# Finer interleaving of MLP pieces with mixer steps in a four-layer encoder trunk, with casts and a mask moved

**Profiler page.** The page is one execution under the profiler, slowest core; times in us unless marked ns, Lnnn a source line. Parts: engine busy times, 40 slices in busy tenths (PEclk is TensorE's granted clock), DMA queues, the critical chain, the costliest instruction groups (busy, mean ns, idle before and its releaser), DMA issues.

```text
span 3766.7 us, 59722 instructions; the slowest of 8 cores (3719.3 to 3766.7 us)
## 1 busy us (share of the span) xinstructions
PE 3212.2 (85%) x17968; PEld 1528.2 (41%) x17968; DVE 1822.5 (48%) x4408; ACT 1419.8 (38%) x2399; POOL 90.2 (2%) x184
## 2 busy tenths in 40 slices
PE   3598989898989898989888878888897888879798
PEld 1243434343434443444344344443444444444443
DVE  3434444444444444444355455554656565565651
ACT  2223333323232323232453443534535354444531
POOL 0000000000000000000000000000000000000000
PEclk9799999999999999999999999999999999999999
DMA  7699676879585867676745757548575463646443
GB/s 145 168 214 238 189 191 180 212 184 223 166 208 162 218 179 207 173 206 188 232 150 162 212 152 215 166 143 222 163 195 180 133 216 113 225 146 209 139 146 123
DMA packets 223715, 686.44 MB, mean 182 GB/s; under 512 B 56688, under 2 KB 82544, under 8 KB 220784
## 3 DMA queue, kind: packets, MB, share of 16 engines
q1 hardware_dynamic: 212496, 589.80, 49.3%
q0 software_dynamic: 10912, 92.81, 15.7%
HBM read 695.55 MB, written 140.59 MB: 222 GB/s over the span
## 4 chain that ended last, share of the span: by engine, by line
PE 66%; DMA 14%; ACT 7%; issue 6%; DVE 6%; DVEq 0%; SPq 0%; ACTq 0%; POOL 0%; POOLq 0%
PE PS L663 38%; PE PS L690 21%; DMA h_kept<-h 5%; DMA h<-h_kept 4%; ACT U L904 3%; DVE U L1089 3%; ACT hs L837 2%; PE PS L778 2%; PE PS L698 2%; PE PS L799 2%; DMA h<-x 2%; ACT junk L810 1%; DMA w_half<-mslot 1%; DMA mslot<-w 1%; DMA U<-wsT 1%
## 5 line engine op out<-in xcount | busy, mean ns | idle before, releaser
L663 PE MATMUL PS<-hnM,mslot 128*128 128x512 bf16 x4608 | 1075.5, 389 | 12.6 <-DMA mslot<-w_half 10.7
L690 PE MATMUL PS<-mslot,hidT 128*128 128x512 bf16 x4608 | 1056.3, 380 | 3.5 <-DMA mslot<-w 3.5
L663 PEld LDWEIGHTS PS<-hnM,mslot 128*128 128x128 bf16 x4608 | 455.1, 100 | 558.1 <-issue 63.2
L690 PEld LDWEIGHTS PS<-mslot,hidT 128*128 128x128 bf16 x4608 | 444.9, 98 | 507.7 <-issue 13.7
L1089 DVE TENSOR_TENSOR U<-PS,U 128x512 f32<-128x512 f32 (+3 forms) x1024 | 453.4, 485 | 230.4 <-PE PS L778 179.9
L860 ACT ACTIVATE rtmp<-PS 128x512 bf16<-128x512 f32 x576 | 342.7, 595 | 522.6 <-PE PS L663 501.8
L904 ACT ACTIVATE U<-U 128x512 bf16<-128x512 f32 x640 | 400.7, 630 | 340.4 <-DVE U L1089 326.0
L1026 DVE TENSOR_TENSOR hidT<-rtmp 128x512 bf16<-128x512 bf16 x576 | 236.0, 422 | 339.1 <-ACT rtmp L860 335.1
L663 PE MATMUL PS<-xslot,actT 128*128 128x512 bf16 x1472 | 336.8, 384 | 24.5 <-DMA xslot<-w 19.0
L799 PE MATMUL PS<-U 128*128 128x65 bf16 x2560 | 181.4, 194 | 205.9 <-ACT U L904 170.2
L810 ACT ACTIVATE junk<-PS 128x512 bf16<-128x512 f32 (+1 forms) x216 | 159.5, 738 | 519.6 <-PE PS L690 297.9
(11 more groups left out here) (67 smaller groups left out, 1934.8 us busy)
## 6 DMA issues: line engine op xcount, KB each, us to landing
mslot<-w_half SPq DMA_DIRECT2D x544, 512.0 KB, 5.4
xslot<-w_half SPq DMA_DIRECT2D x212, 512.0 KB, 6.1
w_half<-w POOLq DMA_DIRECT2D x132, 512.0 KB, 7.7
U<-rb SPq DMA_DIRECT2D x64, 640.0 KB, 5.5
h_kept<-h SPq DMA_DIRECT2D x56, 512.0 KB, 12.4
h<-h_kept SPq DMA_DIRECT2D x56, 512.0 KB, 10.1
mslot<-w POOLq DMA_DIRECT2D x32, 512.0 KB, 11.2
w_half<-mslot SPq DMA_DIRECT2D x32, 512.0 KB, 13.3
```

What stands on the lines that cost most here:

```text
L663: i = pe.matmul(out, lhsT=lhs(kc), rhs=rhs(kc), start=(kc == 0), stop=(kc == 7))
L690: i = pe.matmul(bank(b), lhsT=hidT[:, j, tcol(t)], rhs=w[:, jj % 4, :], start=(j == 0), stop=(j == 31))
```

**Starting point.**

| | before |
|---|---|
| timed runs | 3782.75, 3809.78, 4086.59 us (median 3809.78) |
| profiled execution, its own time | 3768.3 us |
| its span (slowest core, core 4) | 3766.7 us |
| spans of the eight cores | 3719.3 to 3766.7 us |
| granted clock of TensorE, by core | 0.966 to 0.972 |
| TensorE busy | 3212.2 us (85%) |
| VectorE, ScalarE busy | 1822.5 us (48%), 1419.8 us (38%) |
| DMA | 686.44 MB, mean 182 GB/s |
| chain that ended last | PE 66%, DMA 14%, ACT 7%, issue 6%, DVE 6% |
| median from issue to landing: h stored, h loaded, DRAM-to-DRAM cast | 12.4, 10.1, 7.7 us |

**Reference program.**

```python
def rms_norm(x, g):                      # float32
    return x * rsqrt(mean(x * x) + 1e-6) * g

def gmlp_spatial_gating(h, w_in, ln_g, ln_b, w_s, b_s, w_out):
    u, v = split(gelu(h @ w_in), 2)      # 1024 + 1024
    v = layer_norm(v, ln_g, ln_b)        # per block of 128 frames and group of 128 channels:
    gate = einsum('gij,bnjgd->bnigd', masked(w_s), v) + b_s
    return (u * gate) @ w_out

def chunk_band_attention(h, w_q, rel_table, w_o, k_band, v_band, valid):
    # 16 heads of 64; chunks of 64 frames attend to their own and the 8 chunks before
    s = q @ k_band * 0.125 + relative_bias(rel_table)
    return softmax(s) @ v_band @ w_o

def sq_relu_mlp(h, w_up, w_down):        # 1024 -> 4096 -> 1024
    return square(relu(h @ w_up)) @ w_down

for layer in range(4):                   # layers 0, 1: gMLP; layers 2, 3: attention
    if layer == 2: k_band, v_band, valid = shared_kv_band(h, kv_norm_g, w_k, w_v)
    m = mixer(rms_norm(h, g[0]))
    h = h + rms_norm(m, g[1])
    h = h + rms_norm(sq_relu_mlp(rms_norm(h, g[2])), g[3])
```

**Patch.**

- An `up` or `down` piece is issued on TensorE as four steps of two matmuls (`up2`, `down2`), a quarter of a time unit apart, so that mixer steps fall between quarters. The steps `up` and `down` remain for the other engines, 0.76 behind the first quarter. A slab of `down` is reckoned to its own quarters.
- S runs three steps ahead of V in place of two.
- The casts of a slot are spread over 15 to 63 in place of 0.5 to 63.5.
- In the opening, VectorE's clearing of a corner of wsT (the mask) stands at the first `ln` in place of `ws`; 8 of layer 0's 32 MLP slabs are cast from DRAM to DRAM at the steps `gmul` and `out` of the opening and then loaded as bfloat16, in place of a casting load and a store in slot 0.

```diff
@@ -56,6 +56,7 @@
     return out
 
 
+DIRECT = 24
 CASTS = [44, 44, 58, 72, 88, 99, 110, 122, 133, 145, 152, 159, 167, 176]
 SLABS = {s: i for i, s in enumerate(stored_slabs())}
 
@@ -64,15 +65,16 @@
 
     out = []
     for j in range(32):
-        out.append((j, ("up", k, j)))
-        out.append((j + 1.05, ("sqr", k, j)))
+        out += [(j + 0.25 * q, ("up2", k, j, q)) for q in range(4)]
+        out += [(j + 0.76, ("up", k, j)), (j + 1.05, ("sqr", k, j))]
     for hf in range(2):
         for s in range(4):
             for t in range(4):
                 at = 32 + 16 * hf + 4 * s + t
-                out.append((at, ("down", k, hf, s, t)))
+                out += [(at + 0.25 * q, ("down2", k, hf, s, t, q)) for q in range(4)]
+                out.append((at + 0.76, ("down", k, hf, s, t)))
                 if s == 3:
-                    out.append((at + 0.1, ("fsq", k, hf, t)))
+                    out.append((at + 0.8, ("fsq", k, hf, t)))
     return out
 
 
@@ -165,7 +167,7 @@
     x += [(("q", k, 0), 0.2)]
     if l == 2:
         x.append((("k", k, 0), 0.6))
-    x += [(("S", k, 0), 0.3), (("S", k, 1), 0.3)]
+    x += [(("S", k, 0), 0.3), (("S", k, 1), 0.3), (("S", k, 2), 0.3)]
     if l == 2:
         x.append((("stk", k, 0), 0.0))
     for n in range(80):
@@ -174,8 +176,8 @@
             x.append((("q", k, p + 1), 0.3))
             if l == 2:
                 x.append((("k", k, p + 1), 0.3))
-        if n + 2 < 80:
-            x.append((("S", k, n + 2), 0.7 if n % 5 else 0.9))
+        if n + 3 < 80:
+            x.append((("S", k, n + 3), 0.7 if n % 5 else 0.9))
         x.append((("V", k, n), 0.2))
         if n % 5 == 4:
             x.append((("N", k, n // 5), 0.1))
@@ -199,10 +201,10 @@
 def slabs_of(step):
 
     kind, k = step[0], step[1] if len(step) > 1 else None
-    if kind == "up":
+    if kind == "up2":
         return "m", k, [step[2] // 2]
-    if kind == "down":
-        return "m", k, [16 + step[2] * 8 + 2 * step[3] + i for i in range(2)]
+    if kind == "down2":
+        return "m", k, [16 + step[2] * 8 + 2 * step[3] + step[5] // 2]
     names = {"v": lambda: [("v", 2 * step[2] + i) for i in range(2)], "u": lambda: [("u", step[2] // 2)],
              "vv": lambda: [("vv", 2 * step[2] + i) for i in range(2)], "out": lambda: [("o", i) for i in range(4)],
              "q": lambda: [("q", step[2] // 2)], "k": lambda: [("k", step[2] // 2)]}
@@ -215,7 +217,7 @@
 def cast_steps(slot):
 
     own = range(CASTS[slot], CASTS[slot + 1]) if slot + 1 < len(CASTS) else range(0)
-    return [(0.5 + 63 * (i + 0.5) / len(own), ("cast", n)) for i, n in enumerate(own)]
+    return [(15.0 + 48.0 * (i + 0.5) / len(own), ("cast", n)) for i, n in enumerate(own)]
 
 
 def build_plan():
@@ -254,7 +256,7 @@
     plan = []
     early = {}
     for (ring, k, place), n in begun.items():
-        if k == 0:
+        if k == 0 and (ring == "x" or place < DIRECT):
             early.setdefault(next(i for i, st in enumerate(raw) if slabs_of(st)[:2] == (ring, k) and place in slabs_of(st)[2]), []).append((ring + "st", n))
     for at, step in enumerate(raw):
         if step[0] == "start":
@@ -263,6 +265,8 @@
         plan.append(step)
         plan += behind.get(at, [])
         plan += [("mld", n) for n in {("v", 0, 1, 3): (2,), ("u", 0, 5): (3,), ("u", 0, 7): (4, 5)}.get(step, ())]
+        if step[0] in ("gmul", "out") and step[1] == 0:
+            plan.append(("cast", 12 + DIRECT + step[2] + (4 if step[0] == "out" else 0)))
     return plan, uses, begun
 
 
@@ -401,7 +405,7 @@
         def mark(name):
             return Mark(sem(name), tables.setdefault(name, {}))
 
-        c_w = {b: sem(f"cast{b}") for b in range(11, len(SLABS) // 4)}
+        c_w = {b: sem(f"cast{b}") for b in range(9, len(SLABS) // 4)}
         m_slot = [sem(f"mslot_in{i}") for i in range(MRING)]
         x_slot = [sem(f"xslot_in{i}") for i in range(XRING)]
         m_kept = [sem(f"mslot_out{i}") for i in range(MRING)]
@@ -461,7 +465,7 @@
             k, place = USES[ring][n]
             return SLABS[(where(k)[0], "m", place) if ring == "m" else (where(k)[0],) + mixer_slabs(k)[place]]
 
-        direct = {ring: sum(1 for k, _ in USES[ring] if k == 0) for ring in "mx"}
+        direct = {"m": DIRECT, "x": len(mixer_slabs(0))}
 
         def in_slot(ring, n):
 
@@ -509,7 +513,7 @@
                     sp.wait_ge(*mslot_used(n - MRING))
                     if n - MRING < direct["m"]:
                         sp.wait_ge(m_kept[n % MRING], 16 * ((n - MRING) // MRING + 1))
-                    if k == 1:
+                    if k == 1 and place < DIRECT:
                         sp.wait_ge(m_kept[place % MRING], 16 * (place // MRING + 1))
                     if k in first_of and s % 4 == 0:
                         sp.wait_ge(c_w[s // 4], 64)
@@ -602,8 +606,6 @@
         def _(pool):
             for step in PLAN:
                 kind = step[0]
-                if kind in ("up", "down"):
-                    piece = (p_up if kind == "up" else p_down), step[1:]
                 if kind == "mld" and step[1] < direct["m"]:
                     n = step[1]
                     if n >= MRING:
@@ -627,6 +629,8 @@
                         pool.wait_ge(*d_set.at("start"))
                     pool.dma_start(out=wsT[:, :, :], in_=wsT_d[l].rearrange("p (g i) -> p g i", g=8)).then_inc(m_ws, 16)
                     pool.dma_start(out=bsz[0:1, :], in_=bs_d[l:l + 1, :]).then_inc(m_bs, 16)
+                if kind in ("up", "down", "gate", "out"):
+                    piece = {"up": p_up, "down": p_down, "gate": p_gate, "out": p_out}[kind], step[1:]
                 if kind == "cast":
                     n = step[1]
                     pool.wait_ge(*piece[0].at(*piece[1]))
@@ -668,27 +672,31 @@
                 if kind == "start":
                     pe.wait_ge(*a_set.at("ident"))
                     pe.wait_ge(*d_set.at("start"))
-                if kind == "up":
-                    _, k, j = step
-                    if j == 0:
+                if kind == "up2":
+                    _, k, j, q = step
+                    if j == 0 and q == 0:
                         for t in range(4):
                             pe.wait_ge(*d_ev.at("n", k, t))
                     w = mslab(k, j // 2)[:, :].rearrange("p (kc n) -> p kc n", kc=8)
-                    claim(upbank[k, j], (a_relu, (k, j)))
-                    i = mm8(bank(upbank[k, j]), lambda kc: w[:, kc, tcol(j % 2)], lambda kc: hnM[:, kc, :])
-                    i.then_inc(*p_up.tick(k, j))
-                if kind == "down":
-                    _, k, hf, s, t = step
+                    if q == 0:
+                        claim(upbank[k, j], (a_relu, (k, j)))
+                    for kc in (2 * q, 2 * q + 1):
+                        i = pe.matmul(bank(upbank[k, j]), lhsT=w[:, kc, tcol(j % 2)], rhs=hnM[:, kc, :], start=(kc == 0), stop=(kc == 7))
+                    if q == 3:
+                        i.then_inc(*p_up.tick(k, j))
+                if kind == "down2":
+                    _, k, hf, s, t, q = step
                     b = MLP_BANKS[t]
-                    if s == 0:
+                    if s == 0 and q == 0:
                         claim(b, *([(d_copy, (k, t))] if hf == 0 else [(d_fin, (k, t))]))
-                    for jj in range(8):
+                    for jj in (2 * q, 2 * q + 1):
                         j = 8 * s + jj
                         if hf == 0 and t == 0:
                             pe.wait_ge(*d_sqr.at(k, j))
                         w = mslab(k, 16 + 8 * hf + 2 * s + jj // 4)[:, :].rearrange("p (j n) -> p j n", j=4)
                         i = pe.matmul(bank(b), lhsT=hidT[:, j, tcol(t)], rhs=w[:, jj % 4, :], start=(j == 0), stop=(j == 31))
-                    i.then_inc(*p_down.tick(k, hf, s, t))
+                    if q == 3:
+                        i.then_inc(*p_down.tick(k, hf, s, t))
                 if kind == "tr":
                     _, ph, k, t = step
                     b = single[step]
@@ -943,7 +951,7 @@
                     dve.memset(bsz[:, :], 0.0)
                     dve.memset(ones[:, :], 1.0).then_inc(*d_set.tick("start"))
                     dve.wait_ge(m_gT, 16)
-                if kind == "ws":
+                if kind == "ln" and step[2] == 0 and where(step[1])[1] == 0:
                     l = where(step[1])[0]
                     dve.wait_ge(m_ws, 16 * (l + 1))
                     dve.memset(wsT[64:128, :, 0:64], 0.0).then_inc(*d_set.tick("mask", l))
```

**Estimate beforehand.** The prediction took TensorE to bound the kernel, busy 3212 of 3767 us. Attention 155, first quarter 75 and opening 25 gave 255 us off, so 3512, raised to 3545 us for losses; range 3470 to 3650.

**After the run.** The edit saved 9.0% of the run time.

| | before | after |
|---|---|---|
| timed runs, median | 3948.19 us (four runs, from 3782.75) | 3455.55 us (four runs, from 3453.84) |
| ratio, 95% interval | | 0.910 [0.902, 0.918] |
| profiled execution, its own time | 3768.3 us | 3455.8 us |
| span of the slowest core | 3766.7 us | 3454.2 us |
| TensorE busy | 3212.2 us (85%) | 3157.0 us (91%) |

Some runs have one die at a lower clock and take longer; the ratios, and every median time in the text from here on, leave them out, while the medians in the table do not. So some 310 us is the gain that the traces can account for. The three runs of after give a median of 3455.3 us (3453.8 to 3455.8).

What follows compares the result with a forecast made beforehand.

Steps and rivals of the forecast that it cites:

- 155 of the 203 us off: Attention: with quarters and S three ahead, V's waits for exponentials and normalisation, 170.2 + 32.9 us, lose about 155 us.
- S three ahead: Attention: with quarters between steps, gives each V about twice the TensorE work after its S; no size of its own.
- 75 us off: First quarter of a slot: keeping casts out shortens store and reload of h; 75 us off, as spilled traffic leaves part.
- some 170 us: Waits under casts: TensorE's transposes for hs, 122.4 us, and ScalarE for reloaded h in the first stretch, 78.4 + 58.3.
- 25 us off: Opening: VectorE's 46.0 us wait at the mask goes, later slab waits become longer; 25 us off.
- The moved slabs: Opening: the eight moved casts are traffic moved earlier, worth near nothing.
- Some clock or coupling loss: Whole kernel: timed runs slightly above the profile and some likely loss raise the forecast from 3512 to 3545 us.
- The other side named in the prediction: Two-deep buffers keep the S/V wait, casts crowd the slot, boundaries expose weight loads; about 3820 us, chance of slower 0.03.

**Why the prediction was right in direction and too small in size.**

The kernel became faster by a ratio of 0.910 [0.902, 0.918] (3455.55 us); by the spans of the two traces, 3454.2 against 3766.7 us, it gained 312.5. The prediction gave 3545 us, from 255 us off a span of 3767 and 33 us kept back for losses, and a range down to 3470; the measured time lies 14 us under that range. (In what follows a slot is the stretch in which the MLP of one item, a layer on a group of 512 frames, is computed, with the mixer of the next item between its pieces; S is a step of attention that computes scores, and V the step that multiplies their exponentials with the values.)

There are two main causes of about equal size. With only the place of the weight casts moved in the kernel before, it took 3614 us against 3765: 151 us; with only that put back in the changed kernel, 3601 against 3455: 145 us. With the casts and the opening as changed, putting the finer order on top (MLP pieces in quarters between the attention steps) took it from 3598 to 3457 us: 141 us. The opening's mask is worth 15 us. In a row, by medians: 3765 before, 3614 with the casts moved, 3598 with the opening changed too, 3457 with quarters, 3455 with all of it. Against the terms of the prediction that is 151 us for the casts (75 forecast), 17 for the opening (25), 142 for attention (155) and no loss (33 kept back): the term of the casts and the loss make up the whole miss, and the other two were a little too large.

**Attention, "155 of the 203 us off": the gain was about that, the account of it was right only in part.** The prediction held that V waits because three to four S/V steps stand in a clump between two MLP pieces, and that quarters between them and a third score ahead, which give each V about twice the TensorE work between it and its S, cure it. That the clumps cause waits is shown: whole pieces put back with everything else changed cost 91 us, and whole pieces with two scores ahead 142 us. (The edit moves the steps of ScalarE and VectorE for these pieces too, so the finer order is shown as a whole.) "About twice" was wrong. In the list of steps, 6.2 MLP matmuls stand between an S and its V on average before and 8.4 after, and the rise is all the third score's. With quarters and two scores the average is still 6.2. But before, 128 of 560 V had none at all, and with quarters every V has at least 2. The even spread is what gained: with quarters the kernel takes the same time at 6.2 and at 8.4. Of the 203 us, only 79 us came off the wait for exponentials (171 us with whole pieces and two scores, 92 after), and 1 us off the wait for the normalisation (33 to 32), about half of the 155. The rest came from rows that the sum had left out, so that the total came near the forecast is in part luck. In the attention stages, slots 9 to 16, the same matmuls were busy 1563.8 us with whole pieces and two scores and 1537.1 us after, 27 us less; the waits of S for its inputs fell from 25 to 9 us.
**"S three ahead" was named as part of the cure; on top of quarters it is worth nothing that was measured.** With the quarters kept and S two steps ahead again the kernel took 3457 us against 3455. With whole pieces the same third score is worth 52 us (3598 to 3546). Alone it cuts the V with no MLP matmul behind their S from 128 to 14 of 560, and quarters leave none. Their gains overlap, and a sum that lists both would count the wait twice; the prediction rightly had one term for the two.

**The first quarter, "75 us off": this is the term that was mis-sized; it measured 151.** The mechanism was as stated. Casts (weights of later layers, turned to bfloat16 from DRAM to DRAM) in the first quarter of a slot slowed the store of h, the activations, and its reload. ScalarE waited for h, and TensorE's transposes for the scaled rows hs that ScalarE makes of it. With the casts alone moved, ScalarE's wait for h in slots 1 to 8 fell from 126 to 23 us and TensorE's for hs from 122 to 35; with the casts alone put back into the changed kernel they are 124 and 115. In slots 9 to 12, which have casts too, TensorE's wait for hs fell from 47 to 18 us. So 116 of some 170 us went, not 75. The store of h lands in 9.0 us with the casts alone moved and in 12.4 before, at the median. The prediction took off less than half of the 170 us of such waits, since traffic pushed out of the quarter would come back elsewhere. It came back where it cost nothing that shows: with the casts alone moved a load of an MLP slab lands in 6.1 us in place of 5.4 at the median, but TensorE's wait for these slabs in slots 1 to 8 fell from 10.7 to 2.5 us. The second thing missed is the clock: behind each long stop TensorE ran partly at 1.2 GHz (granted clock 0.65 and 0.67 in the two 10 us windows around one of them), so a stop of 12.85 us cost more than itself: the 16 MLP matmuls behind it took 5.97 us, where 8 take 1.89 at full clock. In slots 1 to 8, with the whole change, the idle time fell by 101 us and the busy time for the same matmuls by 12. The Trainium skill, DMA: Bandwidth & Descriptors, Issuing engines are not separate DMA queues, says that transfers of all issuing engines run on the same 16 DMA engines and interleave. The traces agree, as casts on GpSimd's queue in the first quarter lengthened the landing of SyncE's stores from 9.0 to 12.4 us.

**The opening, "25 us off": the cause was right, the size a little high.** VectorE's clearing of a corner of the gating weights (the mask) stood before the first normalisation and waited 46 us for their transfer. Slot 0 ends 24.7 us earlier after on the slowest cores, and 16 us earlier by the median of the eight. With the mask alone put back the first transpose starts at 52.0 us in place of 18.9, and slot 0 ends 22 us later at the median of the cores, but the kernel is only 15 us longer. That part of the 33 us is lost on the way was foreseen, and the reason given, longer waits for weight slabs, shows in part: TensorE's waits for slabs in the opening and slot 0 are 25.5 us before and 31.1 after (29.1 with the mask alone put back). Where the other 7 us go behind slot 0 was not followed. The moved slabs, priced at near nothing, are left with about 1 us by difference, which is less than the 9 us between the two runs that it rests on.

**"Some clock or coupling loss", 33 us kept back: it did not come.** The granted clock (mean over the span, slowest core) rose from 0.966 to 0.986, and this goes with the stops that the casts cause: it is 0.985 with the casts alone moved and 0.969 with the casts alone put back. The other side named in the prediction, that the two-deep buffers set a rate and extra boundaries expose weight loads, did not show: quarters add boundaries, and slots 13 to 16 took 193.6 us each with them and 205.0 without. That the casts would crowd the rest of the slot did not show either, as the waits for MLP slabs fell.

What stays open: the 92 us of waits for exponentials and 32 us for the normalisation that are left after. With the third score taken away they are 94 and 15 us, and the time is the same.

**What to carry to other kernels.**

Before two remedies for one wait are added up, ask whether each alone removes it: spreading a long piece among short dependent steps and giving those steps more lead were worth 141 and 52 us alone and 142 together. Count the work between a producer and its consumer at its fewest and not on average: the average was the same with and without quarters. Background transfers of the same number and size cost 151 us less at another time of the slot: look for the chain of transfers that an engine waits for, here the store and reload of h, and keep the others out of its time, even if the rest of the stage gets fuller. A long stop of TensorE is to be priced with the slower clock after it: in the gMLP slots here, 12 us of busy time beside 101 us of idle time.

**What the runs showed of the hardware.**

Switching TensorE between matmuls of 512 columns and of 65 columns every two matmuls showed no cost in the timeline: two matmuls of 512 columns are followed by the next kind 0.43 us after their start, a quarter of the 1.73 us of a piece of 8, and V and S follow each other at 0.12 and 0.22 us as they do inside a clump.
